# A decoder step on one core: the sample rows' attention within the steps of the prompt's head pairs

## The chip, the cores and the metric

The kernel runs on one core of a Trainium2 chip. TensorE (PE; its weight loads are PEld) multiplies, VectorE (DVE), ScalarE (ACT) and GpSimd (POOL) work beside it, SyncE (SP) issues most DMAs from its own queue. Each engine works through its instructions in order and waits at semaphores. The metric is the device time of one execution in microseconds (us).

## The reference, cut to what matters

A layer serves one prompt of 1024 tokens and 8 sample sequences with one new token each. The sample rows attend to a cache of 1024 keys and values per sequence: the last 128, every fourth of the 384 before, every sixteenth of the first 512, and the new one. Of the three branches (window, dilation) of the reference these are the positions; their shared weights are merged into one bias per head and position.

```
h = rmsnorm(x) * (1 + sc1) + sh1
q_d, k_d, v_d = parts of h @ w_in                  # 12 heads of 64
o_d = dilated_prompt(q_d, k_d, v_d) or dilated_sample(q_d, k_d, v_d, cache_k, cache_v)
x = x + g1 * (concat(o_a, o_d) @ w_o)              # o_a: a linear attention, earlier in the kernel
h = rmsnorm(x) * (1 + sc2) + sh2
x = x + g2 * moe(h)                                # router, groups, top 2 of 16 experts
y = rmsnorm(x)
```

Outputs are y for prompt and samples, the states, the prompt's keys and values and the new key and value rows of the samples.

## The kernel before, in words

The kernel is written out engine by engine, in stages that end at a barrier (stage_end). Stage 1 makes the modulation rows, the first projections and the linear attention. Stage 2 is the prompt's attention, stage 3 the sample rows', stage 4 the product with w_o, the norm and the router, stage 5 the experts, the last the sum and the norm.

Stage 2 goes through six pairs of heads (c = 0 to 5, PAIRS) and in each through eight steps, one for 128 prompt rows (a = 8c + i). In step a, PE makes the scores of step a+1 (L1914, L1918), turns q and k of the next pair in steps 3, 5, 7 and 8 (L1929), projects one or two tiles of the next pair (L1737 to L1739, in step 1 L1943 to L1948; nothing for the sixth pair's successor), in even steps multiplies the values of two steps (values, L1973 to L1990) and turns the probabilities (L2002). DVE adds the bias and takes the maximum of step a+1 (bias_max, L1372), copies q out of the turning banks (L1356), in even steps inverts the sums (L1379, the pair's first of which marks the start of a pair below) and stores the output (L1387), and copies half of the turned probabilities (L1397). ACT makes the exponentials (L1007), copies the other half (L1020), k (L972) and the projections (L992, L993), and splits the next pair's weights into a high and a low f16 half with DVE (L852, L1228). Turned tiles go through two banks by turns: PE may write one only when the copy of what stood in it two turns before is done (slot_free).

SP's queue in stage 2, pair by pair: the bias strips (L575, L577: four loads of 128 rows, from an access pattern that counts 4 x 32 overlapping rows), the weights (L558), the prompt's keys and values out (L612, L614), and the gathered v classes of the next pair back in from there (L583, L584). At its start stand two clearings of the unused rows of slot_rows, 4 MB each (L596).

Stage 3: each sample row's cache rows lie in one piece of 768 columns (12 heads). SP writes q of the 8 rows to memory (L618) and loads it back to all 128 partitions, row by row (L620), with the cache keys (L587 to L589). POOL multiplies (L743), DVE sums per head (key_sums, L1403; the first four in the last four steps of stage 2). PE turns the logits (L2037, L2038), DVE adds the bias and takes the maximum (L1436 to L1442), ACT the exponential (L1052), DVE normalises, PE turns back (L2041, L2042), multiplies the cache values (L2050, L2054), DVE masks (L1454), and PE folds the rows into mixT, the transposed input of w_o (L2061). w_o is loaded then (L646) and split (ACT L1060, DVE L1450).

Stage 4 goes through nine tiles in the order ORDER: the samples first, then eight prompt tiles (project, L2085). The samples' product (L2096) is made in four groups of partitions that are added up (L2101). route (L2121) makes the router's logits; choose and place pick the experts in four batches (BATCHES).

Of the kernel before, what the change touches and what calls it, by code (L numbers as in the profile page):

```python
# [33 lines left out]
P = 128  # L34
D = 1024
# [26 lines left out]
ORDER = (PT,) + tuple(range(PT))  # L62
BATCHES = ((PT, NT), (0, 3), (3, 6), (6, PT))
# [20 lines left out]
for _name, _w in (("ident", P), ("ones", P), ("cum_mid", P), ("cum", P), ("cum_rest", P), ("strict", P),  # L84
                  ("blk", HA * DV), ("oh", GN), ("ohs", CK + 1), ("seq8", NB), ("diag8", NB * HD),
                  ("eprio", NE), ("gprio", NG), ("thr", HALVES), ("before", NE * NE), ("srows", 1), ("addup", 33), ("ecap", NE), ("tokid", NT),
                  ("eps", 1), ("one", 1), ("head32", HD), ("quad", 4)):
    _cols[_name] = (_at, _w)
    _at += _w
# [42 lines left out]
def build(nc, x_prompt, x_sample, state_gla, cache_win_k, cache_win_v, c_prompt, c_sample, w_ada, b_ada, norm1_g,  # L132
# [24 lines left out]
    q_rows = nc.dram_tensor("q_rows", [NB, QW], F32, kind="Internal").ap()  # L157
    slot_rows = nc.dram_tensor("slot_rows", [SLOTS, D], F32, kind="Internal").ap()

    with ExitStack() as ctx:  # L160
# [207 lines left out]
        lg = V(o_sc + 1024, 192).rearrange("p (c n) -> p c n", c=2)
        selfp = V(o_sc + 1216, QW, NB)
        selfl = V(o_sc + 1984, HD, NB)  # L370
        selfd = V(o_sc + 1996, NB * HD, NB)
        srow = V(o_sc + 2092, CK + 1, NB * HD)

        n96 = NB * HD
        smask = [V(A_HT + r * QW, QW) for r in range(2)]
        pself = V(o_sc + 2541, NB, NB * HD)
        pselfT = V(o_sc + 2549, NB * HD, NB)


        a1 = A_T  # L380
        wO = [V(A_T + (6 + 2 * g) * D, 2 * D) for g in range(4)]
        wOh = [V(A_T + (14 + 2 * g) * D, D).bitcast(F16) for g in range(4)]
        wOl = [V(A_T + (15 + 2 * g) * D, D).bitcast(F16) for g in range(4)]
        assert A_T + 22 * D <= ARENA
        xr = [V(a1 + s * D, D) for s in range(2)]; a1 += 2 * D
        sqj2 = V(a1, D); a1 += D
        bcG1 = V(a1, D); a1 += D
        h2T = V(a1, D).rearrange("p (k n) -> p k n", k=KC); a1 += D
        rw = V(a1, KC * NE).rearrange("p (k n) -> p k n", k=KC); a1 += KC * NE
        assert a1 <= A_T + 6 * D  # L390
        a1 = A_T + 6 * D
        h2 = [V(a1 + s * D, D) for s in range(2)]; a1 += 2 * D
        bcA2, bcS2 = (V(a1 + i * D, D) for i in range(2)); a1 += 2 * D
# [4 lines left out]
        opart = h2[1]  # L398

        assert a1 <= A_T + 12 * D  # L400
# [35 lines left out]
        assert o_used + PIECE <= A_CONST + _cols["seq8"][0]  # L436
# [36 lines left out]
        kc_in = [sem(f"kc_in{i}") for i in range(4)]; vc_in = [sem(f"vc_in{i}") for i in range(2)]  # L473
# [26 lines left out]
        def low_made(eng, e, p):  # L500

            eng.wait_ge(plo_ok, e * PIECES + (p + 1))

# [20 lines left out]
        def _(sp):  # L524
# [20 lines left out]
            sp.dma_start(dist_far.rearrange("(h n) -> h n", h=HD), bias_far).then_inc(gout, 16)  # L545
            sp.dma_start(sS, sgla).then_inc(wG_in, 16)
# [14 lines left out]
            load_w(1, w0)  # L561
            sp.wait_ge(state_ok, 1 + PT)
# [4 lines left out]
            sp.wait_ge(gout, 16 * (HA + 3))  # L567
# [18 lines left out]
            def load_cache(dst, src, b, s_in):  # L586
                sp.dma_start(dst[:, 0], src[b, 896:1024]).then_inc(s_in, 16)  # L587
                sp.dma_start(dst[0:96, 1], src[b, 512:896].rearrange("(n r) d -> n r d", r=4)[:, 0]).then_inc(s_in, 16)
                sp.dma_start(dst[96:128, 1], src[b, 0:512].rearrange("(n r) d -> n r d", r=16)[:, 0]).then_inc(s_in, 16)  # L589
# [4 lines left out]
            sp.wait_ge(cleared, 4)  # L594
            for h in range(2):
                sp.dma_start(slot_rows[NE * P:, 512 * h:512 * h + 512].rearrange("(t p) n -> p t n", p=P),  # L596
                             zeros.unsqueeze(1).broadcast_to([P, MT - NE, 512])).then_inc(rows_zero, 16)
            for c in range(PAIRS - 1):
# [1718 lines left out]
```

## Time and profile before

| | us |
|---|---|
| median of 3 runs | 1280.56 (1275.46 to 1283.6) |
| profiled execution, its own time | 1285.93 |
| its span | 1284.3 |
| PE busy | 1062.3 (83%) |
| DVE busy | 571.6 (45%) |
| ACT busy | 496.2 (39%) |
| POOL busy | 125.7 (10%) |

The busy shares are means over stages with different limits: in slices of the span PE's share is nine tenths or more for most of stages 2, 4 and 5, and between one and six tenths around 600 us. DMA moved 231 MB at a mean of 180 GB/s.

### The profile page before, as it was taken

To read this page: it belongs to the slowest core of one execution; us is meant where nothing else is said; L and a number is where in the kernel's file an instruction comes from. 1 tells how busy PE (TensorE), PEld (TensorE's weight loads), DVE (VectorE), ACT (ScalarE), POOL (GpSimd) and SP (SyncE) were. 2 spreads that over 40 slices of the span, in tenths; PEclk is the share of its full clock that TensorE was granted. 3 is DMA by queue.
4 is the path that set the end of the run, shared out by engine and by line. 5 is a ranking of instruction groups with operands and counts; after the bars stand their busy time and mean duration, and the time that the engine had idled before them with its cause. 6 is when DMAs were issued, how large, how long until landed. Compare 5 with 4: busy or idle time off the path is not lost.

```text
span 1284.3 us, 19210 instructions
## 1 busy us (share of the span) xinstructions
PE 1062.3 (83%) x7177; PEld 591.4 (46%) x7178; DVE 571.6 (45%) x960; ACT 496.2 (39%) x836; POOL 125.7 (10%) x118
## 2 busy tenths in 40 slices
PE   4599999988999999994679993199999999999900
PEld 1255467745565655562235542044555455545400
DVE  1544343432323333336456647345446345444358
ACT  1422262342434434341232223147446446454333
POOL 0000001100000000008010013210000000100032
PEclk9699996789999999997589995599999999999955
DMA  9945410091313121049912116659978898879164
GB/s 333 337 168 211 118 47 1 13 347 48 101 30 85 41 70 49 13 125 266 272 40 96 69 50 196 245 201 381 372 260 310 272 370 300 277 266 367 47 231 181
DMA packets 128409, 231.42 MB, mean 180 GB/s; under 512 B 10491, under 2 KB 49176, under 8 KB 128183
## 3 DMA queue, kind: packets, MB, share of 16 engines
q1 hardware_dynamic: 114280, 195.01, 45.7%
q0 software_dynamic: 7168, 21.06, 4.8%
q10 hardware_dynamic: 6896, 14.45, 2.9%
q8 instruction: 44, 0.72, 0.2%
q14 instruction: 21, 0.17, 0.0%
HBM read 196.62 MB, written 33.87 MB: 179 GB/s over the span
## 4 chain that ended last, share of the span: by engine, by line
PE 72%; DMA 7%; DVE 7%; SPq 6%; ACT 4%; issue 3%; POOL 1%; DVEq 0%; POOLq 0%; ACTq 0%
PE banks L2199 9%; PE banks L2085 6%; PE banks L1737 6%; PE banks L1739 6%; PE banks L1738 6%; PE banks L2163 4%; PE banks L2165 4%; PE banks L2164 4%; PE banks L2209 3%; PE banks L2002 2%; PE banks L2222 2%; PE banks L1918 2%; DMA arena<-slot_rows,ids 1%; PE banks L2170 1%; PE banks L2121 1%
## 5 line engine op out<-in xcount | busy, mean ns | idle before, releaser
L1599 DVE SCALAR_TENSOR_TENSOR arena<-arena 128x2048 f16<-128x2048 f32 x64 | 143.8, 2288 | 103.0 <-ACT arena L1102 103.0
L1737 PE MATMUL banks<-arena 128*128 128x384 f16 (+1 forms) x472 | 156.1, 331 | 1.4 <-DVE arena L1238 1.4
L1738 PE MATMUL banks<-arena 128*128 128x384 f16 (+1 forms) x472 | 155.8, 330 | 0.0
L1739 PE MATMUL banks<-arena 128*128 128x384 f16 (+1 forms) x472 | 155.8, 330 | 0.0
L1102 ACT ACTIVATE arena<-arena 128x2048 f16<-128x2048 f32 x64 | 118.9, 1911 | 48.3 <-issue 24.0
L2199 PE MATMUL banks<-arena 128*128 128x512 f32 x256 | 113.7, 597 | 0.0
L2163 PE MATMUL banks<-arena 128*128 128x512 f16 x256 | 98.1, 383 | 2.6 <-DVE arena L1627 2.6
L2164 PE MATMUL banks<-arena 128*128 128x512 f16 x256 | 98.0, 383 | 0.0
L2165 PE MATMUL banks<-arena 128*128 128x512 f16 x256 | 98.0, 383 | 0.0
L2085 PE MATMUL banks<-arena 128*128 128x512 f16 x384 | 89.3, 395 | 0.0
L1007 ACT ACTIVATE arena<-arena 128x128 f32<-128x128 f32 (+7 forms) x96 | 53.5, 558 | 75.8 <-DVE arena L1372 75.8
L2199 PEld LDWEIGHTS banks<-arena 128*128 128x128 f32 x256 | 47.3, 190 | 55.5 <-issue 53.6
L1372 DVE CUSTOM_DVE_ANT_0 arena<-banks,arena 128x128 f32<-128x128 f32 (+7 forms) x96 | 43.6, 492 | 46.2 <-PE banks L1918 42.0
L1737 PEld LDWEIGHTS banks<-arena 128*128 128x128 f16 x472 | 46.6, 99 | 36.8 <-issue 9.1
L1739 PEld LDWEIGHTS banks<-arena 128*128 128x128 f16 x472 | 46.6, 99 | 31.9 <-issue 1.7
L2085 PEld LDWEIGHTS banks<-arena 128*128 128x128 f16 x384 | 38.7, 102 | 48.1 <-issue 7.7
L1738 PEld LDWEIGHTS banks<-arena 128*128 128x128 f16 x472 | 46.6, 99 | 29.4 <-issue 1.5
L2170 PE MATMUL banks<-arena 128*128 128x128 f32 x192 | 31.4, 281 | 34.0 <-DMA arena<-h_rows,gidx 34.0
L1397 DVE COPY arena<-banks 128x256 f32<-128x256 f32 (+3 forms) x72 | 27.2, 406 | 71.0 <-PE banks L2002 70.7
L1387 DVE TENSOR_TENSOR arena<-banks,arena 128x128 f32<-128x128 f32 x48 | 15.0, 394 | 90.5 <-ACT arena L1013 90.5
L1627 DVE TENSOR_TENSOR arena<-banks,arena 128x1024 f16<-128x1024 f32 x24 | 29.4, 1224 | 55.6 <-ACT arena L1116 55.6
L2002 PE MATMUL banks<-arena 128*128 128x128 f32 (+3 forms) x276 | 43.4, 277 | 11.8 <-ACT arena L1007 4.5
(350 smaller groups left out, 1633.7 us busy)
## 6 DMA issues: line engine op xcount, KB each, us to landing
arena<-in_moe_w_gate_dram SPq DMA_DIRECT2D x32, 1024.0 KB, 6.2
arena<-in_moe_w_up_dram SPq DMA_DIRECT2D x32, 1024.0 KB, 8.9
arena<-in_moe_w_down_dram SPq DMA_DIRECT2D x16, 2048.0 KB, 12.7
arena<-in_w_ada_dram SPq DMA_DIRECT2D x12, 2048.0 KB, 12.0
arena<-in_w_in_dram SPq DMA_DIRECT2D x18, 512.0 KB, 6.4
slot_rows<-arena SPq DMA_DIRECT2D x2, 4096.0 KB, 20.7
slot_rows<-arena ACTq DMA_DIRECT2D x32, 256.0 KB, 7.4
out_dram<-arena SPq DMA_DIRECT2D x15, 512.0 KB, 3.3
```

Of the source, the lines that this page charges most:

```text
L1007: A(p, p, ACT.Exp, scale=-1.0, bias=nmx[:, at:at + 1], accum_out=den[:, col:col + 1]).then_inc(p_ok, 1)
L1102: A(w_hi[s][p // 2][:, (p % 2) * PIECE:(p % 2 + 1) * PIECE], stage[p], ACT.Copy, scale=WS).then_inc(phi_ok, 1)
L1599: v.scalar_tensor_tensor(out=w_lo[s][p // 2][:, part], in0=stage[p], scalar=WS, in1=w_hi[s][p // 2][:, part], op0=ALU.mult, op1=ALU.subtra ...
L1737: mm(out, hTh[:, k, tok], wh(k), start=(first and k == ks[0]), stop=False)
L1738: mm(out, hTh[:, k, tok], wl(k), start=False, stop=False)
L1739: done = mm(out, hTl[:, k, tok], wh(k), start=False, stop=(last and k == ks[-1]))
L2002: last = tr(out[0:w, j * P:(j + 1) * P], p[:, o:o + w], ident)
L2085: last = mm(bank(b + h), x, w, start=(k == 0 and i == 0), stop=(k == KC - 1 and i == 2))
L2163: mm(out, xh[:, k], wh(k), start=(k == 0), stop=False)
L2164: mm(out, xh[:, k], wl(k), start=False, stop=False)
L2165: done = mm(out, xl[:, k], wh(k), start=False, stop=(k == ks[-1]))
L2199: last = mm(bank(5 + h), hidT[:, k * P:(k + 1) * P], wD[s][:, k * D + h * 512:k * D + h * 512 + 512], start=(k == 0), stop=(k == 3))
```

## The change

Stage 3 is gone. The sample rows' attention is done for one pair of heads within that pair's eight steps. The cache is loaded in slices of 128 columns (2 heads), 1 MB of keys and 1 MB of values a pair; q is written and loaded back per pair, 512 KB on 128 partitions. The bias of the samples is written to memory in stage 1 and loaded per pair, as are four of the modulation rows, whose place the slices take and which come back in the stage of w_o (by DMA in place of POOL's broadcasts). The two clearings of slot_rows stand behind the loads of the classes of pairs 1 and 2. In the pair's steps stand: key sums (DVE, step 2), logits (PE, 3), maximum (DVE, 3), exponential (ACT, 4), normalisation (DVE, 4), turns (PE, 5), probabilities (ACT, 5), values (PE, 7), mask (DVE, 7), fold and output in step 1 of the next pair. w_o is loaded in the last pair, split by ACT in its steps 2 to 5 and by DVE in 3 to 6. In the stage of w_o the samples are the fourth tile.

```diff
-ORDER = (PT,) + tuple(range(PT))
-BATCHES = ((PT, NT), (0, 3), (3, 6), (6, PT))
+ORDER = (0, 1, 2, PT, 3, 4, 5, 6, 7)
+BATCHES = ((0, 3), (PT, NT), (3, 6), (6, PT))
...
+            def load_cache(dst, src, c, s_in):
+                w = slice(c * P, (c + 1) * P)
+                sp.dma_start(dst[:, :, 0], src[:, 896:1024, w].rearrange("b s d -> s b d")).then_inc(s_in, 16)
...
+            def sample_loads(c):
+                if c >= 1:
+                    sp.wait_ge(sp_ok, 2 * c - 1)
+                sp.dma_start(sb2, samp_bias[:, 2 * c:2 * c + 2]).then_inc(sb_in, 16)
+                sq_ready(sp, c)
+                sp.dma_start(q_rows[c % 2].rearrange("(b n) -> b n", b=NB), sq[c % 2][:, 0:P]).then_inc(q_out, 16)
...
+                sp.wait_ge(q_out, 16 * (c + 1))
+                sp.dma_start(sQ.rearrange("p b n -> p (b n)"), q_rows[c % 2:c % 2 + 1].partition_broadcast(P)).then_inc(sk_in, 16)
...
+                load_cache(sV, cv, c, sv_in)
             load_strip(0)
+            load_cache(sK, ck, 0, sk_in)
...
-            for h in range(2):
-                sp.dma_start(slot_rows[NE * P:, 512 * h:512 * h + 512].rearrange("(t p) n -> p t n", p=P),
...
                 load_strip(c + 1)
+                sample_loads(c)
...
+                    if b == 1:
+                        sp.wait_ge(slog_ok, c + 1)
+                        load_cache(sK, ck, c + 1, sk_in)
...
                 load_classes(c + 1)
+                if c < 2:
+                    sp.wait_ge(cleared, 4)
+                    sp.dma_start(slot_rows[NE * P:, 512 * c:512 * c + 512].rearrange("(t p) n -> p t n", p=P),
+                                 zeros.unsqueeze(1).broadcast_to([P, MT - NE, 512])).then_inc(rows_zero, 16)
+            sample_loads(PAIRS - 1)
+            for g in range(4):
...
+                sp.dma_start(wO[g].rearrange("p (k n) -> p k n", k=2), w_o_v[:, 2 * g:2 * g + 2]).then_inc(wO_in[g], 16)
...
+            for c in range(PAIRS):
+                pool.wait_ge(sk_in, 64 * (c + 1))
+                nc.gpsimd.tensor_tensor(sK, sK, sQ.unsqueeze(2).broadcast_to([P, NB, 2, P]), ALU.mult).then_inc(sprod, 1)
...
+                if i == 4:
+                    sample_exp(c)
...
+                if i == 5:
+                    sample_probs(c)
+                if c == PAIRS - 1 and 2 <= i < 6:
+                    high_wO(i - 2)
...
-                if a >= STEPS - 4:
-                    key_sums(a - (STEPS - 4))
+                if i == 1 and c >= 1:
+                    sample_out(c - 1)
+                if i == 2:
+                    key_sums(c)
+                if i == 3:
+                    sample_max(c)
+                if i == 4:
+                    sample_norm(c)
+                if i == 7:
+                    sample_mask(c)
+                if c == PAIRS - 1 and 3 <= i < 7:
+                    low_wO(i - 3)
...
+            def sample_values(c):
+                pe.wait_ge(sexp_ok, 2 * c + 2)
+                pe.wait_ge(sv_in, 48 * (c + 1))
+                for r in range(2):
+                    at = S6 + r * P
+                    for j in range(2):
+                        for g in range(4):
+                            mm(banks[32 * g:32 * g + 32, at:at + P], spZ[:, j, 4 * r + g], sV[:, 4 * r + g, j], start=(j == 0), stop=False,
...
+                if i == 3:
+                    pe.wait_ge(fin_ok, a // 2)
+                    sample_logits(c)
```

SP's queue at the border between the first and the second pair shows where q stands. The first two rows are the loads of the classes of the next pair, then come the strips (dist_bias, dist_far), the weights and the keys out. Before:

```order
L583 DMA arena<-out_dram 128x4x128 [waits v_out0]
L584 DMA arena<-out_dram 64x4x128
L575 DMA arena<-dist_bias 128x1x256 [waits s_read]
L577 DMA arena<-dist_far 128x1x192
L575 DMA arena<-dist_bias 128x1x256
L577 DMA arena<-dist_far 128x1x192
L558 DMA arena<-in_w_in_dram 128x8x128 [waits wlo_ok]
L558 DMA arena<-in_w_in_dram 128x8x128 x2
L612 DMA out_dram<-arena 128x2x128 [waits qkv_ok] x4
```

Now the clearing (slot_rows), and behind the strips the bias of the samples, the q write (q_rows as target), the two new rows and the load of q on all partitions:

```order
L585 DMA arena<-out_dram 128x4x128 [waits v_out1]
L586 DMA arena<-out_dram 64x4x128
L640 DMA slot_rows<-arena 128x16x512 [waits cleared]
L577 DMA arena<-dist_bias 128x1x256 [waits s_read]
L579 DMA arena<-dist_far 128x1x192
L577 DMA arena<-dist_bias 128x1x256
L579 DMA arena<-dist_far 128x1x192
L597 DMA arena<-samp_bias 16x1x257 [waits sp_ok]
L599 DMA q_rows<-arena 8x128 [waits qkv_ok]
L603 DMA out_dram<-arena 8x128 [waits new_out]
L604 DMA out_dram<-arena 8x128
L606 DMA arena<-q_rows 128x1024 [waits q_out]
```

The q write stands behind a 4 MB clearing and four strips, and its load behind it.

DVE in the third step of the second pair and at the start of the fourth. The first two rows are copies of turned probabilities, the ISA rows bias and maximum of the step that follows. Before:

```order
L1397 COPY arena<-banks 128x2x128 [waits o_ps,sl_ps]
L1397 COPY arena<-banks 32x128
L1372 ISA arena<-banks,arena 128x352 [waits s_ps,sl_ps]
L1372 ISA arena 128x1
L1372 ISA arena<-banks,arena 128x352 [waits s_ps,sl_ps]
L1372 ISA arena 128x1
L1356 TENSOR_SCALAR arena<-banks 128x128 [waits sl_ps]
```

Now the key sums (TENSOR_REDUCE, 8 rows x 2 blocks x 2 heads) and three small ops on the new keys stand between, the first behind POOL's product (sprod):

```order
L1415 COPY arena<-banks 128x2x128 [waits o_ps,sl_ps]
L1415 COPY arena<-banks 32x128
L1423 TENSOR_REDUCE arena<-arena 128x8x2x2 [waits sam_ps,sprod]
L1427 TENSOR_TENSOR arena<-arena 8x128 [waits qkv_ok]
L1428 TENSOR_REDUCE arena<-arena 8x2 [waits dve_link]
L1429 TENSOR_TENSOR arena<-arena 8x16 [waits dve_link]
L1390 ISA arena<-banks,arena 128x352 [waits s_ps,sl_ps]
L1390 ISA arena 128x1
L1390 ISA arena<-banks,arena 128x352 [waits s_ps,sl_ps]
L1390 ISA arena 128x1
L1374 TENSOR_SCALAR arena<-banks 128x128 [waits sl_ps]
```

The bias and the maximum moved behind a wait for POOL.

DVE at the split of w_o. Before, in the stage of the sample rows, behind the mask (banks, 128x768):

```order
L1444 RECIPROCAL arena<-arena 96x1 [waits sexp_ok]
L1445 TENSOR_SCALAR arena<-arena 96x257 [waits dve_link]
L1446 TENSOR_TENSOR arena<-arena 96x8 [waits dve_link]
L1454 TENSOR_TENSOR arena<-banks,arena 128x768 [waits sam_ps]
L1450 SCALAR_TENSOR_TENSOR arena<-arena 128x2048 [waits whi_ok]
L1454 TENSOR_TENSOR arena<-banks,arena 128x768 [waits sam_ps]
L1450 SCALAR_TENSOR_TENSOR arena<-arena 128x2048 [waits whi_ok] x3
```

Now a low half (SCALAR_TENSOR_TENSOR, 128x2048) stands in each of four steps of the last pair, here the fourth and fifth:

```order
L1440 TENSOR_SCALAR arena<-arena 16x1 [waits dve_link]
L1462 SCALAR_TENSOR_TENSOR arena<-arena 128x2048 [waits whi_ok]
L1397 RECIPROCAL arena<-arena 128x4 [waits sl_ps,p_ok]
L1390 ISA arena<-banks,arena 128x384 [waits s_ps,sl_ps]
L1390 ISA arena 128x1
L1390 ISA arena<-banks,arena 128x384 [waits s_ps,sl_ps]
L1390 ISA arena 128x1
L1405 TENSOR_TENSOR arena<-banks,arena 128x4x32 [waits ts_act,o_ps]
L1405 TENSOR_TENSOR arena<-banks,arena 128x4x32
L1415 COPY arena<-banks 128x2x128 [waits o_ps,sl_ps]
L1415 COPY arena<-banks 96x128
```

The inverse, the maximum and the copies of the fifth step moved behind a low half, which waits for ACT's high half (whi_ok).

## Rows read from the trace of the kernel before

**Rows 1.** Windows: us, busy PE, PEld, DVE, ACT, POOL, PEclk, DMA share, GB/s.
```profile
385.00:445.00 60.00, 58.47 (x550) 35.81 (x550) 19.70 (x67) 24.26 (x78) 0.00 (x0) 1.00 0.23 60
...
561.00:597.00 36.00, 28.67 (x372) 18.30 (x368) 21.33 (x62) 15.41 (x49) 18.52 (x7) 0.95 0.94 249
...
597.00:649.00 52.00, 23.61 (x127) 9.07 (x127) 26.78 (x27) 10.19 (x11) 9.63 (x4) 0.52 0.86 237
...
657.00:762.00 105.00, 98.00 (x519) 52.48 (x519) 60.40 (x121) 32.07 (x45) 9.26 (x10) 0.95 0.19 66
```

**Rows 2.** Chain that ended last, around the sample rows: start us, us, what.
```profile
559.24 0.18 PE banks L1739
...
569.73 7.65 DMA arena<-q_rows
...
657.07 5.07 PE banks L2085 x23
```

**Rows 3.** Timeline of PE, sample rows: start us, us, engine, line, operation.
```profile
625.87 1.94 PE L2050 MATMUL banks<-arena 128*32 128x256 f32 x16
...
627.74 1.04 PE L2054 MATMUL banks<-arena 8*12 8x256 f32 x8
...
638.98 5.28 PE L2061 MATMUL banks<-arena 128*128 128x4 f32 x24
...
655.19 1.88 PE L2101 MATMUL banks<-arena 128*8 128x512 f32 x4 [1.13 <-ACT arena L1073]
```

**Rows 4.** Timeline of SP's queue, first pair and third.
```profile
264.72 6.88 SPq L596 DMA_DIRECT2D slot_rows<-arena  x2
...
271.71 11.82 SPq L583 DMA_DIRECT2D arena<-out_dram  x1
...
386.98 0.56 SPq L575 DMA_DIRECT2D arena<-dist_bias  x1
```

**Rows 5.** DMA view, 269.5 to 287.5 (clearing), 328.2 to 331.2 (strips).
```profile
DMA packets 3523, 7.22 MB, mean 401 GB/s; under 512 B 16, under 2 KB 16, under 8 KB 3519
...
DMA packets 244, 0.22 MB, mean 74 GB/s; under 512 B 7, under 2 KB 243, under 8 KB 243
```

**Rows 6.** Timeline of PE: pairs 0 and 2, turns and wait for classes.
```profile
283.82 0.82 PE L2002 MATMUL banks<-arena 128*64 128x128 f32 x6
...
293.01 1.09 PE L1973 MATMUL banks<-arena 128*64 128x256 f32 x12 [3.13 <-DMA arena<-out_dram]
...
407.44 0.82 PE L2002 MATMUL banks<-arena 128*64 128x128 f32 x6
```

**Rows 7.** Timeline of DVE in the third pair.
```profile
382.77 0.17 DVE L1379 RECIPROCAL arena<-arena 128x4 f32<-128x4 f32 x1
...
404.15 0.48 DVE L1356 TENSOR_SCALAR arena<-banks 128x128 f32<-128x128 f32 x2
```

**Rows 8.** DMA view, 560 to 600: load of classes, mean rate.
```profile
arena<-out_dram SPq DMA_DIRECT2D x1, 256.0 KB, 3.7
...
DMA packets 5418, 9.82 MB, mean 246 GB/s; under 512 B 529, under 2 KB 2577, under 8 KB 5414
```

**Rows 9.** Timeline of SP, DVE and POOL from the last pair on.
```profile
566.28 0.49 SPq L618 DMA_DIRECT2D q_rows<-arena  x1
...
572.00 0.61 DVE L1397 COPY arena<-banks 128x256 f32<-128x256 f32 x2
...
580.95 1.75 DVE L1403 TENSOR_REDUCE arena<-arena 128x24 f32<-128x1536 f32 x1 [1.17 <-POOL arena L743]
...
591.75 3.44 POOL L743 TENSOR_TENSOR arena<-arena 128x1536 f32<-128x1536 f32 x1 [0.60 <-DMA arena<-q_rows]
...
596.24 0.62 DVE L1387 TENSOR_TENSOR arena<-banks,arena 128x128 f32<-128x128 f32 x2 [1.64 <-ACT arena L1013]
...
640.00 6.68 DVE L1450 SCALAR_TENSOR_TENSOR arena<-arena 128x2048 f16<-128x2048 f32 x3
```

**Rows 10.** Windows again: the clock behind a wait of PE.
```profile
260.90:267.70 6.80, 4.48 (x29) 2.12 (x30) 3.48 (x10) 4.77 (x11) 0.00 (x0) 0.50 0.94 265
```

More of the change, by code:

```diff
@@ L381, in build @@
[L381 to L384, printed above, removed]
+        n16 = 2 * NB
+        a2 = A_MOD
+        sK = V(a2, 2048).rearrange("p (b j n) -> p b j n", b=NB, j=2); a2 += 2048
+        sV = V(a2, 2048).rearrange("p (b j n) -> p b j n", b=NB, j=2); a2 += 2048
+        sQ = V(a2, D).rearrange("p (b n) -> p b n", b=NB); a2 += D
@@ new lines, in build @@
+        sq = [V(a2 + s * 384, 384, NB) for s in range(2)]; a2 += 2 * 384
+        spZ = V(a2, 512).rearrange("p (j b n) -> p j b n", j=2, b=NB); a2 += 512
+        lg = V(a2, 2 * n16).rearrange("p (j n) -> p j n", j=2); a2 += 2 * n16
+        srow = V(a2, CK + 1, n16); a2 += CK + 3
+        selfp, selfl, selfd = V(a2, P, NB), V(a2 + P, 2, NB), V(a2 + P + 2, n16, NB); a2 += P + 2 + n16
+        pself, pselfT = V(a2, NB, n16), V(a2 + NB, n16, NB); a2 += NB + n16
+        smask = V(a2, 2 * P); a2 += 2 * P
@@ L385, in build @@
+        assert a2 <= A_F
+        sb2 = V(o_sbias, CK + 1, n16)
+        st2 = [V(o_stat + i, 1, n16) for i in range(4)]
+        S6 = 3328
+        wO = [V(A_F + 2 * g * D, 2 * D) for g in range(4)]
+        wOh = [V(A_T + 2 * g * D, D).bitcast(F16) for g in range(4)]
+        wOl = [V(A_T + (2 * g + 1) * D, D).bitcast(F16) for g in range(4)]
+        assert A_T + KC * 768 + 2 * D == A_T + 8 * D
+        a1 = A_T + 8 * D
         xr = [V(a1 + s * D, D) for s in range(2)]; a1 += 2 * D
         sqj2 = V(a1, D); a1 += D
-        bcG1 = V(a1, D); a1 += D
@@ L472, in build @@
         hT_hi = sem("hT_hi")
-        kc_in = [sem(f"kc_in{i}") for i in range(4)]; vc_in = [sem(f"vc_in{i}") for i in range(2)]
+        sk_in = sem("sk_in"); sv_in = sem("sv_in"); q_out = sem("q_out"); sb_in = sem("sb_in"); new_out = sem("new_out"); sfin_ok = sem("sfin_ok")
+        mod_in = sem("mod_in")
         self_ok = sem("self_ok"); slog_ok = sem("slog_ok"); sprod = sem("sprod")
@@ L1088, in _ @@
                     high_mix(s + 2)
+                if s + 1 == PS:
+                    act.wait_ge(part_ps, 1)
+                    b = 1024 * (PS % 2)
+                    A(opart, banks[:, b:b + D], ACT.Copy).then_inc(part_ok, 1)
                 if t == PT - 1:
@@ new lines, in sample_max @@
+            def sample_max(c):
+                dve.wait_ge(sam_ps, 4 * c + 1)
+                dve.wait_ge(sb_in, 16 * (c + 1))
+                lk.done(v.scalar_tensor_tensor(out=srow[:, 0:CK], in0=banks[0:n16, S6:S6 + CK], scalar=DH ** -0.5, in1=sb2[:, 0:CK],
+                                               op0=ALU.mult, op1=ALU.add), wait=False)
+                lk.done(v.scalar_tensor_tensor(out=srow[:, CK:CK + 1], in0=banks[0:n16, 3072:3073], scalar=DH ** -0.5,
+                                               in1=sb2[:, CK:CK + 1], op0=ALU.mult, op1=ALU.add))
+                lk.done(v.tensor_reduce(st2[0], srow, AX_X, ALU.max))
+                v.tensor_scalar(st2[1], st2[0], -1.0, None, ALU.mult).then_inc(sp_ok, 1)
@@ new lines, in sample_norm, with sample_mask @@
+            def sample_norm(c):
+                dve.wait_ge(sexp_ok, 2 * c + 1)
+                lk.done(v.reciprocal(st2[3], st2[2]))
+                lk.done(v.tensor_scalar(srow, srow, st2[3], None, ALU.mult))
+                v.tensor_tensor(pself, srow[:, CK:CK + 1].broadcast_to([n16, NB]), C("seq2", n16), ALU.mult).then_inc(sp_ok, 1)
+            def sample_mask(c):
+                dve.wait_ge(sam_ps, 4 * c + 3)
+                for r in range(2):
+                    last = v.tensor_tensor(smask[:, r * P:(r + 1) * P].rearrange("p (h d) -> p h d", h=2),
+                                           banks[:, S6 + r * P:S6 + (r + 1) * P].rearrange("p (h d) -> p h d", h=2),
+                                           C("head32").unsqueeze(2).broadcast_to([P, 2, DH]), ALU.mult)
+                last.then_inc(smask_ok, 1)
@@ L1405, in _, with sample_out, low_wO @@
+            def sample_out(c):
+                dve.wait_ge(sam_ps, 4 * c + 4)
+                v.tensor_copy(mixT[:, c + 2, S:TOK], banks[:, S6:S6 + NB]).then_inc(sfin_ok, 1)
+            def low_wO(g):
+                dve.wait_ge(whi_ok, 2 * PAIRS + 2 + (g + 1))
+                v.scalar_tensor_tensor(out=wOl[g], in0=wO[g], scalar=WS, in1=wOh[g], op0=ALU.mult, op1=ALU.subtract).then_inc(wlo_ok, 1)
             for b in range(4):
@@ L1471, in _ @@
             low_mix(0)
-            lk.done(v.memset(banks[:, 2048:2048 + D], 0.0), wait=False)
+            low_mix(1)
             lk.done(v.tensor_tensor(sel8, ident[:, 0:NB], ident[:, 32:32 + NB], ALU.add))
```

365 lines of the change are left out of this document (165 added, 200 removed).

## The prediction, made before the changed kernel was run

> **What bounds the kernel now.** I read the windows by stage first, then the chain of waits between two of them, then the timelines of SP, PE and DVE in one pair, then the DMA view. In a middle pair TensorE is busy 58.5 of 60 us, DVE 19.7 and ACT 24.3 [rows 1]: the prompt attention is bound by PE, and whatever is put on PE there is paid in full. Behind it lie 52 us in which PE is busy 23.6 at half clock [rows 1]; these are the sample rows' attention and the split of w_o. From PE's last projection for the sixth pair (559.42) to its first product with w_o for prompt rows (657.07) pass 97.6 us [rows 2]. The change takes on this stretch and pays for it in the six pairs. All sums are against the profiled execution, 1285.9 us, which lies 5.3 above the median of 1280.6; I carry the difference over to the median.
>
> **The last pair, and what is saved.** In the new order DVE does the key sums of pair 5 behind its copies of the pair's third step, which end at 572.6 [rows 9]. They need the product of POOL, and that needs the q broadcast. SP gets to the q write at about 566.9 (566.28 as now, and one issue for the bias [rows 9]); 3.45 us later, as now [rows 2, 9], it issues the broadcast, 570.3; a 256 KB load lands 3.7 us after its issue [rows 8], I take 3.9 for 512 KB. POOL multiplies 2048 columns for 1536 now: 3.44 x 4/3 = 4.6 us [rows 9], done at 578.8. DVE then sums 2048 columns, 1.75 x 4/3 = 2.3, and does three ops on 8 rows, about 1.0: free at 582.1, some 6 us of waiting and 3.3 of work late. What the pair still had to do from 572.6 ended at 596.9 [rows 9]; without the four key sums of 1.75 and some waits that is about 17.5 us. To it come on DVE four low halves of w_o of 2.23 (6.68 for three [rows 9]), 8.9, and maximum, normalisation and mask, about 2.9. DVE, ACT and PE wait for each other in every step there (the low half waits for ACT's high half, the copies behind it for PE), so I add these up and hide none: 582.1 + 17.5 + 8.9 + 2.9 = 611.4. If all of it hid in DVE's waits it were 599.6; if ACT's waits for w_o came on top, some 618. The halves of the mixed rows then take 2.6, and PE, idle for a third of the pair, runs partly at half clock: +3. First product with w_o at 617, **40 us earlier** (33 to 52). The products of the sample rows with w_o, inside the 97.6 us now, come back in the PE-bound stretch: 48 products in groups of four, at full clock 12 x 0.22 = 2.6, and 1.9 for adding up [rows 3]: **+4.5**.
>
> **PE's new work in pairs 0 to 4.** Per pair 24 products of 128 columns in groups of four. At half clock 256 columns took 1.94 for 16 and 1.04 for 8 [rows 3]; half the columns at twice the clock is a quarter, 0.75. Five small turns and a one-column product, about 0.2 each (0.22 for such weights at half clock [rows 3]) 1.0 in all with the two folds, and four places at which PE stops for a semaphore, 0.17 each. That is 2.4 a pair, between 1.6 and 4: **+12** (8 to 20). The new ops of ACT (1.5 us a pair) lie in its free 35 us.
>
> **The new wait in pairs 0 to 4: q behind the transfers of SP's queue.** DVE's key sums stand in the third step, ahead of the bias maximum and the q copy that free the slot for PE's turns of the fourth. In the third pair PE comes to these turns at 407.44 [rows 6], 24.7 us behind the pair's first reciprocal at 382.77 (T [rows 7]). DVE has the slot free 4.8 us after POOL ends (2.3 + 1.0, the maximum 1.0, the copy 0.48 [rows 7]). So POOL may end at T+19.9; later than that PE waits, one for one.
>
> When does POOL end? SP now issues, in this order, the v classes, for pairs 1 and 2 a 4 MB clearing of slot_rows, four bias strips, bias, q write, two outputs, then it waits for the q write and issues the broadcast. The queue serves in order: the class load issued at 271.71 behind two such clearings held SP for 11.8 us, and PE waited 3.1 us for it at 293.01 [rows 4, 6]. A clearing moves at 401 GB/s [rows 5], 10.5 us for 4.2 MB. The strips, 512 rows, move at 81 packets a us (244 in 3 us, 74 GB/s [rows 5]), so 6.3 us a pair; the clearing had 195 packets a us (3523 in 18), so the strips seem to use a few engines only. The q write has eight rows and counts as landed with its last, so I let it wait for the strips too; B has the other case.
> The Trainium skill (DMA: Bandwidth & Descriptors, How many engines) says that a copy runs on the largest number of engines, up to 16, that divides the slowest dimensions of both sides, and on the lowest-numbered of them: four for a strip, whose source counts 4 x 32 rows, eight for the q write, four of them the strips' own. The trace agrees for the strips. By this rule the q write waits for the strips.
>
> Pairs 3 and 4: strips issued from T+4.2 (386.98 [rows 4]), on the way some 1.7 later (an estimate, half of the 3.7 of the load above), moved by T+12.2; write seen T+13.1, broadcast issued 13.7, landed 17.4, POOL T+22: PE waits about 2 us. Pairs 1 and 2: everything 10.5 later, POOL T+32.4, 12.4 us of waiting each. Pair 0 has no clearing any more, but 1 MB of keys in front; at the 246 GB/s of the cache loads [rows 8] +4.3. The classes that landed at 292.8 come 20.9 (two clearings) earlier and 4.3 later, 276.2; strips 282.5, q seen 283.4, broadcast 287.7, POOL 292.3, slot free 297.1 against PE at 283.82 [rows 6]: 13.3, and the 3.1 of waiting for classes is gone: +10.2. Sum 10.2 + 24.8 + 4 = **+39**; if nothing of it happened, -3. A wait of that length also lowers the clock: after 4.5 us of idling 6.8 us ran at 0.50 [rows 10]; I put 2 us to each of the three, **+6**.
>
> The rest of the edits: order of the tiles, batches and reloads of the modulation rows are the same work in another place, with 12 us of PE products (48 x 0.22 [rows 2, 3] per tile) ahead of the first use of the broadcast rows; 98 of 105 us there is PE [rows 1]. One more small DMA in the first stage: under 0.5. I put both at nothing.
>
> **Sum**: -40 + 4.5 + 12 + 39 + 6 = +21.5, 1307 for a profiled execution, **1302** for the median.
>
> **Rivals.**
> A. As above, 1302, own range 1290 to 1314. For it: the class load that waited out the clearings. Chance 0.58.
> B. The q write runs past the strips, but not past the clearing, so that only the broadcast is held, by the strips' engines. Then the broadcast lands 1.2 behind the strips and POOL ends some 4 us earlier: 8.6 of waiting in pairs 1 and 2, 9.3 - 3.1 in pair 0, nothing in 3 and 4: -40 + 4.5 + 12 + 23.4 + 5 = +5, 1286. For it: the strips leave most of the engines free [rows 5]. Chance 0.15. By the skill's rule above it would not happen.
> C. The other side: the broadcast is in time in all pairs, because SP's transfers overlap more than I think or the clearing is drained before. Then PE's waits fall away, and with them the wait for classes: -40 + 4.5 + 12 - 3 = -26.5, **1254**. It decides where POOL ends before T+20. Against it: one class load that stood 20 us behind 8 MB. Chance 0.15.
> D. The last pair hides the w_o split and the sample ops under its waits (it ends near 600 and not 611), with the waits of A: 12 less, 1290. For it: DVE is busy 21.3 of 36 us there now [rows 1]. Chance 0.12.
>
> **Numbers.** A measurement here can tell about 1%, 12.8 us, from no change: under 1267.8 is faster, over 1293.4 slower. C is faster nearly always, B seldom: 0.18. B, most of D and the low end of A are the same: 0.27. The rest, 0.55, is slower. The range takes A and its upper bounds (waits for w_o in the last pair, PE ops at 4 us a pair), B and D and reaches half way into C: 1260 to 1320. The likeliest case's own is 1290 to 1314.
>
> **What would show it.** In the new profile DVE's largest idle groups should be ahead of the key sums, released by POOL, about 10 us in each of the first three pairs and 2 in the next two; POOL's products should wait for the load from q_rows, and that should be issued some 10 us later in pairs 1 and 2 than in 3 and 4, counted from the pair's first reciprocal. Middle pairs should last about 76, 76, 64 and 64 us from reciprocal to reciprocal, for 59.4 now. From the last pair's start to the first product with w_o should pass about 58 us. I am wrong if POOL's products end before the DVE copies of the third step, or if the last pair is over in 40 us.

## The result, and the profile after

The changed kernel takes 1297.28 us (median of 4 runs, 1293.24 to 1300.88) against 1280.63 of the kernel before: ratio 1.0104, 95% interval 1.0064 to 1.0145. It is slower by 1.0%, 4.7 us below the forecast of 1302 and within the likeliest case's own range. The profiled executions differ by 14.9 us (spans 1299.2 and 1284.3); the sum of the prediction had 21.5.

The windows of the kernel before, cut from one pair's first reciprocal to the next; the fifth row runs from the sixth pair's start to the first product of prompt rows with w_o, the sixth on to the first expert. Columns as in [rows 1].

```profile
321.74:382.77 61.03, 59.51 (x544) 35.90 (x540) 19.40 (x67) 23.64 (x73) 0.00 (x0) 0.97 0.22 58
382.77:442.16 59.39, 57.86 (x544) 35.34 (x540) 19.51 (x68) 23.64 (x73) 0.00 (x0) 1.00 0.23 60
442.16:501.50 59.34, 57.81 (x544) 35.33 (x540) 19.36 (x67) 23.64 (x73) 0.00 (x0) 1.00 0.23 60
501.50:560.92 59.42, 57.90 (x545) 35.33 (x540) 19.43 (x67) 23.65 (x73) 0.00 (x0) 1.00 0.12 33
560.92:657.00 96.08, 58.94 (x551) 29.21 (x547) 49.52 (x92) 26.62 (x61) 31.72 (x14) 0.70 0.84 227
657.00:828.20 171.20, 117.25 (x617) 65.72 (x617) 98.44 (x234) 46.58 (x60) 27.73 (x22) 0.82 0.35 115
```

The same stretches of the changed kernel:

```profile
332.77:408.00 75.23, 63.07 (x601) 38.29 (x599) 24.51 (x82) 24.32 (x77) 4.49 (x1) 0.91 0.45 139
408.00:483.14 75.14, 64.77 (x601) 38.84 (x599) 24.41 (x81) 24.25 (x77) 4.50 (x1) 0.91 0.44 138
483.14:546.76 63.62, 62.11 (x601) 37.89 (x599) 24.27 (x81) 24.36 (x77) 4.53 (x1) 0.97 0.35 98
546.76:609.57 62.81, 60.75 (x601) 37.21 (x599) 24.34 (x81) 24.25 (x77) 4.54 (x1) 1.00 0.27 73
609.57:655.76 46.19, 33.69 (x429) 21.68 (x428) 29.49 (x78) 24.29 (x58) 4.75 (x2) 0.87 0.41 146
655.76:843.13 187.37, 129.11 (x668) 69.80 (x669) 99.01 (x242) 46.94 (x61) 27.05 (x20) 0.79 0.36 120
```

The pairs carry what was forecast (75, 75, 64 and 63 us for 76, 76, 64 and 64). The serial stretch of 96 us is 46 long, which gives back 50; and the stage of w_o, for which 4.5 us were forecast, takes 16 us more. Behind it both need the same 456.1 us to the end.

TensorE's timeline in the changed kernel shows the waits in the first three pairs, each at the turns of the fourth step, which [rows 6] had without one (brackets: us of idling and who ended it). The last row, in the sixth pair, waits for the key sums' small ops themselves:

```profile
292.54 1.53 PE L2047 MATMUL banks<-arena 128*64 128x128 f32 x6 [8.77 <-DVE arena L1374]
...
367.96 1.46 PE L2047 MATMUL banks<-arena 128*64 128x128 f32 x6 [10.65 <-DVE arena L1374]
...
443.08 1.53 PE L2047 MATMUL banks<-arena 128*64 128x128 f32 x6 [8.86 <-DVE arena L1374]
...
627.15 0.58 PE L2060 MATMUL banks<-arena 128*16 128x128 f32 x2 [5.05 <-DVE arena L1429]
```

L1374 is the copy of q that stands behind the key sums. DVE's timeline names their releaser: POOL, for 9.3, 11.1 and 9.4 us, and in pair 3 nobody.

```profile
288.08 2.29 DVE L1423 TENSOR_REDUCE arena<-arena 128x32 f32<-128x2048 f32 x1 [9.26 <-POOL arena L748]
...
363.41 2.29 DVE L1423 TENSOR_REDUCE arena<-arena 128x32 f32<-128x2048 f32 x1 [11.05 <-POOL arena L748]
...
438.62 2.29 DVE L1423 TENSOR_REDUCE arena<-arena 128x32 f32<-128x2048 f32 x1 [9.35 <-POOL arena L748]
...
504.34 2.26 DVE L1423 TENSOR_REDUCE arena<-arena 128x32 f32<-128x2048 f32 x1
```

POOL in turn waits for the load from q_rows, here in pair 1:

```profile
358.88 4.49 POOL L748 TENSOR_TENSOR arena<-arena 128x2048 f32<-128x2048 f32 x1 [70.83 <-DMA arena<-q_rows]
```

SP's timeline at the start of pair 1 (with clearing, from 332.77) and of pair 3 (without, from 483.14), in the second column how long SP was held by the issue:

```profile
334.73 0.60 SPq L640 DMA_DIRECT2D slot_rows<-arena  x1
335.37 4.39 SPq L577 DMA_DIRECT2D arena<-dist_bias  x1
339.81 2.70 SPq L579 DMA_DIRECT2D arena<-dist_far  x1
342.56 2.68 SPq L577 DMA_DIRECT2D arena<-dist_bias  x1
345.28 1.22 SPq L579 DMA_DIRECT2D arena<-dist_far  x1
346.54 3.20 SPq L597 DMA_DIRECT2D arena<-samp_bias  x1
349.78 0.47 SPq L599 DMA_DIRECT2D q_rows<-arena  x1
...
354.70 0.36 SPq L606 DMA_DIRECT2D arena<-q_rows  x1
...
485.08 0.56 SPq L577 DMA_DIRECT2D arena<-dist_bias  x1
...
488.42 0.51 SPq L599 DMA_DIRECT2D q_rows<-arena  x1
...
494.11 0.36 SPq L606 DMA_DIRECT2D arena<-q_rows  x1
...
613.47 0.46 SPq L599 DMA_DIRECT2D q_rows<-arena  x1
...
615.61 0.35 SPq L606 DMA_DIRECT2D arena<-q_rows  x1
```

Counted from the pair's start the broadcast is issued after 21.9 us with the clearing and after 11.0 without. The clearing does not only pass ahead of q: SP itself is held at the issues behind it, 14.4 us from the first strip to the q write, where pair 3 needs 3.3. Behind strips the q write is seen 5.7 us after its issue in pair 3 (4.9 to 6.5 in pairs 0 to 4), in the sixth pair, which loads none, after 2.1.

### The profile page after: what moved, and what is told of

Its sections match the earlier page's. It is cut to its first block, busy times and chain, and to the rows that moved or that the text cites. A ratio compares the mean times of both kernels' runs of the same rounds, so it can differ in the third digit from the quotient of the medians.

```text
span 1299.2 us, 19807 instructions
## 1 busy us (share of the span) xinstructions
PE 1071.8 (82%) x7404; PEld 597.8 (46%) x7405; DVE 576.8 (44%) x1022; ACT 497.9 (38%) x855; POOL 119.7 (9%) x112
## 4 chain that ended last, share of the span: by engine, by line
PE 63%; DVE 8%; DMA 8%; issue 7%; SPq 6%; ACT 3%; POOL 2%; POOLq 1%; DVEq 0%; ACTq 0%
PE banks L2269 9%; PE banks L1770 5%; PE banks L1771 5%; PE banks L1772 5%; PE banks L2146 4%; PE banks L2233 4%; PE banks L2235 4%; PE banks L2234 4%; PE banks L2279 3%; PE banks L2292 2%; DMA q_rows<-arena 2%; PE banks L2047 2%; DMA arena<-slot_rows,ids 1%; POOL arena L748 1%; DMA arena<-q_rows 1%
## 5 line engine op out<-in xcount | busy, mean ns | idle before, releaser
L1631 DVE SCALAR_TENSOR_TENSOR arena<-arena 128x2048 f16<-128x2048 f32 x64 | 143.8, 2288 | 102.9 <-ACT arena L1120 102.9
L1770 PE MATMUL banks<-arena 128*128 128x384 f16 (+1 forms) x472 | 158.3, 335 | 1.4 <-DVE arena L1256 1.4
L1771 PE MATMUL banks<-arena 128*128 128x384 f16 (+1 forms) x472 | 157.7, 334 | 0.0
L1772 PE MATMUL banks<-arena 128*128 128x384 f16 (+1 forms) x472 | 157.5, 334 | 0.0
L2146 PE MATMUL banks<-arena 128*128 128x512 f16 x384 | 91.2, 401 | 1.8 <-DVE arena L1500 1.8
L2047 PE MATMUL banks<-arena 128*128 128x128 f32 (+3 forms) x276 | 45.6, 287 | 43.7 <-DVE arena L1374 28.6
L748 POOL TENSOR_TENSOR arena<-arena 128x2048 f32<-128x2048 f32 x6 | 27.1, 4514 | 344.1 <-DMA arena<-q_rows 344.1
L2047 PEld LDWEIGHTS banks<-arena 128*128 128x128 f32 (+3 forms) x276 | 30.2, 138 | 58.2 <-ACT arena L1030 39.3
## 6 DMA issues: line engine op xcount, KB each, us to landing
arena<-in_moe_w_down_dram SPq DMA_DIRECT2D x16, 2048.0 KB, 12.4
```

Source lines behind the costliest of these rows:

```text
L1631: v.scalar_tensor_tensor(out=w_lo[s][p // 2][:, part], in0=stage[p], scalar=WS, in1=w_hi[s][p // 2][:, part], op0=ALU.mult, op1=ALU.subtra ...
L1770: mm(out, hTh[:, k, tok], wh(k), start=(first and k == ks[0]), stop=False)
L1771: mm(out, hTh[:, k, tok], wl(k), start=False, stop=False)
L1772: done = mm(out, hTl[:, k, tok], wh(k), start=False, stop=(last and k == ks[-1]))
L2047: last = tr(out[0:w, j * P:(j + 1) * P], p[:, o:o + w], ident)
L2146: last = mm(bank(b + h), x, w, start=(k == 0 and i == 0), stop=(k == KC - 1 and i == 2))
```

## Experiments

Ratios are to the kernel before on the same chip, with 95% intervals; the changed kernel stands at 1.0104.

**The clearing behind q.** In the loop over the pairs:

```diff
                 load_strip(c + 1)
                 sample_loads(c)
+                if 1 <= c < 3:
+                    sp.wait_ge(cleared, 4)
+                    sp.dma_start(slot_rows[NE * P:, 512 * (c - 1):512 * c].rearrange("(t p) n -> p t n", p=P),
+                                 zeros.unsqueeze(1).broadcast_to([P, MT - NE, 512])).then_inc(rows_zero, 16)
...
                 load_classes(c + 1)
-                if c < 2:
-                    sp.wait_ge(cleared, 4)
-                    sp.dma_start(slot_rows[NE * P:, 512 * c:512 * c + 512].rearrange("(t p) n -> p t n", p=P),
-                                 zeros.unsqueeze(1).broadcast_to([P, MT - NE, 512])).then_inc(rows_zero, 16)
```

> The changed kernel with one edit: the two clearings of slot_rows stand behind the sample loads of pairs 1 and 2 (q write, broadcast, cache values) and no longer ahead of the strips and of q. Theory (the clearing in SP's queue keeps the strips, the q write and so the broadcast back): pairs 1 and 2 last as pairs 3 and 4 do, 63.6 us for 75.2, so 23 us less, about 1274; pair 0 keeps its 75. Rival (the delay is the strips and the way of q through memory, the clearing moves beside them): under 3 us less, 1294 or more. Rival (the clearing collides with whatever it stands beside, here the weights and the keys out): pairs 1 and 2 lose half of it again, about 1285.

1275.01 us, 0.9928 (0.9895 to 0.9960). Windows of pairs 1 and 2:

```profile
331.23:394.84 63.61, 62.10 (x601) 37.89 (x599) 24.34 (x81) 24.36 (x77) 4.53 (x1) 0.97 0.53 164
394.84:457.15 62.31, 60.59 (x601) 37.24 (x599) 24.37 (x81) 24.25 (x77) 4.54 (x1) 1.00 0.52 166
```

They are as long as pairs 3 and 4, and SP issues the broadcast 10.7 us after the pair's start (341.95). Pair 0 keeps its wait (9.02). The clearing's place alone makes the kernel slower than before instead of faster.

**q ahead of everything.** The write and the load of q become two functions; the write goes behind the values of the pair before, the load behind the classes:

```diff
             load_strip(0)
+            write_q(0)
             load_cache(sK, ck, 0, sk_in)
...
                     load_classes(0)
+                    load_q(0)
...
                 sp.dma_start(vp_v[:, :, (c + 1) * P:(c + 2) * P], vb[(c + 1) % 2]).then_inc(v_out[(c + 1) % 2], 16)
+                write_q(c + 1)
                 sp.wait_ge(v_out[(c + 1) % 2], 16 * (c // 2 + 1))
                 load_classes(c + 1)
+                load_q(c + 1)
```

> The changed kernel with q written right behind the values of the pair before and loaded back right behind the classes, in every pair ahead of clearing and strips (in pair 0 behind the first strips and ahead of the cache keys). Theory: POOL is done before the third step in every pair; the waits of PE of 8.8, 10.7 and 8.9 us go, with the half clock behind them, and DVE's waits in pair 4 and in the last pair (0.8 and 3.1): pair 0 10 us shorter, pairs 1 and 2 11.6 each, the last 3: 36 us less, about 1261. Rival (something else than q binds the third step, as POOL's product beside DVE or the cache keys): under 10 us less, 1287 or more.

1264.64 us, 0.9851 (0.9791 to 0.9910). Windows of the five pairs 1 to 5, the last up to the first product with w_o:

```profile
323.94:385.90 61.96, 60.45 (x601) 37.32 (x599) 24.44 (x82) 24.36 (x77) 4.54 (x1) 1.00 0.55 169
385.90:447.85 61.95, 60.44 (x601) 37.34 (x599) 24.38 (x82) 24.37 (x77) 4.53 (x1) 1.00 0.57 167
447.85:509.80 61.95, 60.44 (x601) 37.33 (x599) 24.25 (x82) 24.36 (x77) 4.53 (x1) 1.00 0.37 101
509.80:573.38 63.58, 62.07 (x601) 37.80 (x599) 24.26 (x82) 24.37 (x77) 4.51 (x1) 0.97 0.27 72
573.38:620.55 47.17, 33.78 (x429) 21.84 (x428) 29.49 (x78) 24.41 (x58) 4.75 (x2) 0.84 0.44 143
```

DVE waits for POOL no more in pairs 1 to 4, and 0.9 us in pair 0, which is 10 us shorter. The pairs with nothing in the way show the price of PE's new work by itself: 60.44 us busy for 57.86, 2.6 a pair. The 3 us forecast for the last pair did not come: DVE still waits 2.9 us for POOL there.

**q behind the clearing, ahead of the strips.** As the last, but write and load go behind the clearing, at the end of the loop's body:

```diff
                                  zeros.unsqueeze(1).broadcast_to([P, MT - NE, 512])).then_inc(rows_zero, 16)
+                write_q(c + 1)
+                load_q(c + 1)
```

> As the kernel with q first, but in pairs 1 and 2 the q write and the broadcast stand behind the clearing, still ahead of the strips. Theory (both hold q back, the clearing by its 10.5 us, the strips by some 6): in pairs 1 and 2 a wait of 3 to 4 us stays of the 9 to 11, pairs of 67; pair 0 and the last as with q first: 27 us less than the changed kernel, about 1270. Rival (the clearing alone holds q back): pairs 1 and 2 stay at 75, 13 us less, 1284. Rival (the strips alone): as with q first, 1261.

1270.77 us, 0.9900 (0.9868 to 0.9931). Pairs 1 and 2, then the waits of PE in them (timeline):

```profile
328.82:398.19 69.37, 62.88 (x601) 38.23 (x599) 24.50 (x81) 24.32 (x77) 4.50 (x1) 0.95 0.49 151
398.19:463.81 65.62, 62.39 (x601) 37.74 (x599) 24.39 (x82) 24.25 (x77) 4.54 (x1) 0.97 0.51 158
```

```profile
358.35 1.46 PE L2055 MATMUL banks<-arena 128*64 128x128 f32 x6 [4.98 <-DVE arena L1382]
...
425.87 0.49 PE L2055 MATMUL banks<-arena 128*64 128x128 f32 x3 [1.50 <-DVE arena L1382]
```

5.0 and 1.5 us of waiting, 3.2 on average. The three runs and the changed kernel are the corners of a square: in pairs 1 and 2, with clearing and strips ahead of q, PE waits 10.7 and 8.9 us, with the clearing alone 5.0 and 1.5, with the strips alone nowhere (0.5 and 1.0 in pairs 3 and 4 of that run), with neither nowhere. The waits do not add up, but the delays of the broadcast nearly do: counted from the pair's start it is issued after 3.9 us with neither, after 10.7 and 10.9 with the strips, after 16.5 and 15.1 with the clearing, after 21.9 and 21.8 with both. The strips' 7 us use up the time that PE can spare; beside them nearly all of the clearing's 11 is waited out. That the strips hold the small q write (rival B had it pass them) is seen in the 5.7 us against 2.1 above. By the Trainium skill (DMA: Bandwidth & Descriptors, How many engines) both use the lowest-numbered engines, the strips four and the q write eight; these two numbers agree with that, and so does the DMA share while strips and q write pass, 0.29 from 488.50 to 494.10 and 0.21 from 350.50 to 354.70, where four of 16 would be 0.25. The row that the prediction had, 81 packets a us of 195, did not show four by itself.

**The split of w_o behind the last pair.**

```diff
-                if c == PAIRS - 1 and 2 <= i < 6:
-                    high_wO(i - 2)
             store_spread(STEPS // 2 - 1)
+            for g in range(4):
+                high_wO(g)
...
-                if c == PAIRS - 1 and 3 <= i < 7:
-                    low_wO(i - 3)
...
             store_out(STEPS // 2 - 1)
+            for g in range(4):
+                low_wO(g)
```

> The changed kernel with the split of w_o into halves taken out of the last pair's steps and put behind the last output (ACT's four high halves, DVE's four low ones), loads as they are. By the sum of the prediction the four low halves lie openly in the last pair (8.9 us), and behind it ACT and DVE need about 11 for them: 2 us more, 1299. Rival (the pair hides them in waits): 11 us more, 1308.

1302.97 us, 1.0166 (1.0113 to 1.0219). Windows from the sixth pair's start to its last reciprocal, and from there to the first product with w_o:

```profile
608.47:645.34 36.87, 29.75 (x373) 18.44 (x371) 19.18 (x69) 14.93 (x51) 4.52 (x1) 0.86 0.49 171
645.34:661.91 16.57, 3.77 (x56) 3.16 (x56) 10.97 (x10) 9.58 (x7) 0.22 (x1) 0.71 0.08 24
```

In the changed kernel the first of them (609.57 to 649.20) takes 39.6 and the second 6.6. So the halves of w_o cost 2.8 us within the pair, not 8.9, and 10.0 behind it: 7.2 longer, between the two theories and nearer to the rival, since two thirds are hidden: within the pair DVE is idle 12.2 us of 39.6 with the low halves and 17.7 of 36.9 without them.

**The clearing moved in the kernel before.** One part of the change alone, with the clearing of half c behind load_classes(c + 1):

```diff
-            sp.wait_ge(cleared, 4)
-            for h in range(2):
-                sp.dma_start(slot_rows[NE * P:, 512 * h:512 * h + 512].rearrange("(t p) n -> p t n", p=P),
-                             zeros.unsqueeze(1).broadcast_to([P, MT - NE, 512])).then_inc(rows_zero, 16)
...
                 load_classes(c + 1)
+                if c < 2:
+                    sp.wait_ge(cleared, 4)
+                    sp.dma_start(slot_rows[NE * P:, 512 * c:512 * c + 512].rearrange("(t p) n -> p t n", p=P),
+                                 zeros.unsqueeze(1).broadcast_to([P, MT - NE, 512])).then_inc(rows_zero, 16)
```

> The kernel before with one part of the change alone: the two clearings of slot_rows moved behind the loads of the classes of pairs 1 and 2. Theory (the place of the clearing costs only because q now stands behind it; here only bias strips stand there, needed a third of a pair later): PE's wait of 3.1 us for the classes goes, 1278, ratio 0.998; PE waits nowhere in pairs 1 and 2. Rival (the clearing at that place delays the strips or classes enough to hold DVE's bias by itself): 10 us or more above 1281, ratio 1.008 or more.

1277.76 us, 0.9955 (0.9926 to 0.9984). In its trace PE's wait of 3.1 us for the classes is gone, and in pairs 1 and 2 PE stops for nothing that it did not stop for before. The place that costs the changed kernel 23 us costs nothing where q doesn't stand behind it.

**Counting one tile later.** On PE (and on DVE place(0), choose(1) and place(1) each one normed later):

```diff
             route(3)
-            count(0)
             project(5)
             route(4)
-            count(1)
+            count(0)
             project(6)
             route(5)
+            count(1)
```

> The changed kernel with the choice's counting one tile later on PE (the first two count products behind the next project and route) and the placing behind the next normed on DVE. Theory (in the stage of w_o PE waits 2.7 and 1.2 us for DVE's choice, since the first batch has three tiles): 4 us less, ratio 1.007 to the kernel before. Rival (DVE is late there in any order, the wait turns up at the next tile's product): no difference, 1.010.

1292.52 us, 1.0072 (1.0043 to 1.0100). PE in the stage of w_o, first in the changed kernel, from its first product to the last batch's count:

```profile
655.76 23.28 PE L2146 MATMUL banks<-arena 128*128 128x512 f16 x96 [1.81 <-DVE arena L1500]
...
697.23 4.44 PE L2158 MATMUL banks<-arena 128*32 128x512 f16 x48
...
706.26 3.58 PE L2166 MATMUL banks<-arena 128*8 128x512 f32 x4
...
725.51 0.66 PE L2197 MATMUL banks<-arena 128*128 128x48 f32 x2 [2.74 <-DVE arena L1578]
726.39 11.76 PE L2146 MATMUL banks<-arena 128*128 128x512 f16 x48
...
743.31 0.61 PE L2197 MATMUL banks<-arena 128*128 128x16 f32 x2 [1.21 <-DVE arena L1576]
744.19 13.07 PE L2146 MATMUL banks<-arena 128*128 128x512 f16 x48
...
807.45 0.64 PE L2197 MATMUL banks<-arena 128*128 128x32 f32 x2 [6.41 <-DVE arena L1578]
```

With the counting later the window of this stretch is

```profile
660.23:804.94 144.71, 126.10 (x664) 67.93 (x664) 81.82 (x205) 43.11 (x59) 14.14 (x14) 0.88 0.31 93
```

144.7 us for 151.7: the two waits (4.0) are gone (0.5 at another place), the products of the prompt rows take 89.8 us in all for 91.2, the count products run at full clock (0.9 less), and a wait for DVE at the last tile is 2.45 us for 4.07. This last 1.6 is not owed to the counting alone: the kernel before has 4.07 there too. The time fell by about 4 us; its interval overlaps that of the changed kernel, so the 7 rest on the traces, here and in the last experiment.

**Samples first in the stage of w_o.** ORDER and BATCHES as before, with the calls on PE, DVE and ACT in the order of the kernel before:

```diff
-ORDER = (0, 1, 2, PT, 3, 4, 5, 6, 7)
-BATCHES = ((0, 3), (PT, NT), (3, 6), (6, PT))
+ORDER = (PT,) + tuple(range(PT))
+BATCHES = ((PT, NT), (0, 3), (3, 6), (6, PT))
```

> The changed kernel with the order of the tiles and batches of the kernel before (samples first in the stage of w_o). Theory (of the 16 us by which the stretch from the first product of prompt rows with w_o to the first expert got longer, 8 are the samples' products, which any order has, and 4 the waits for the choice): the waits of 2.7 and 1.2 us go, and about 3 us come ahead of the first product, where the fold of the last pair, its copy, the halves and the partial sums are passed one by one: 0 to 2 us less, ratio 1.009. Rival (the order itself is what costs the 12 us): 10 us less, 1.002.

1297.26 us, 1.0103 (1.0050 to 1.0155): no difference in time. The window from its first product, now the samples', to the last count:

```profile
656.66:799.46 142.80, 123.28 (x664) 66.56 (x664) 81.45 (x200) 43.79 (x59) 13.79 (x14) 0.89 0.30 92
```

142.8 us, 8.9 below the changed kernel; in the kernel before the same stretch (649.28 to 793.11) took 143.8. The first product comes 49.2 us after the last pair's start (607.49), for 46.2. So beside what the counting costs the order itself costs about 2 us in this stretch, less than the 3 that come ahead of it, and the theory's 0 to 2 us fit the times. The traces have 5.9 us less; that this doesn't show in the times stays open, as these runs spread over 16 us and the profiled one, 1292.44, is among the shorter of them.

**q first and counting later together**, both edits as above.

> The changed kernel with q first in every pair and the counting one tile later, both edits together. Theory: 33 us for q as measured (ratio 0.985) and 4 for the counting, 0.982, about 1260. Rival (the counting brings nothing): 0.985, 1264.

1252.17 us, 0.9759 (0.9710 to 0.9808): faster than both kernels, 31 us below the one before on the same chip (1283.55) and 8 below the theory. In its trace the pairs 1 to 4 take 61.95 us each, and the stretch from the first product with w_o (620.69) to the last count 144.6, for 151.7 (620.55 to 772.26) with q first alone. So the trace shows the 7 us of the counting a second time; why the times fell by some 5 us more than that is open.

## Why the prediction was right, and where two terms were off

All against the profiled executions; the rows are rounded.

| stretch | forecast | measured |
|---|---|---|
| pair 0, from PE's first turns (262.70 before, 261.88 now) | +14.6 | +11.9 |
| pair 1 | +16.8 | +14.2 |
| pair 2 | +16.8 | +15.8 |
| pairs 3 and 4 | +8.8 | +7.7 |
| last pair to first w_o product of prompt rows | -40 | -49.9 |
| stage of w_o | +4.5 | +16.2 |
| rest | 0 | -0.9 |
| sum | +21.5 | +14.9 |

**The wait for q: right, in place, cause and size.** The chain was q write behind clearing and strips, broadcast, POOL, key sums, bias maximum and q copy, PE's turns. Every link has its row above; PE waits 8.8, 10.7 and 8.9 us for 10.2 + 3.1, 12.4 and 12.4 forecast, and the runs with the clearing behind q and with q first remove it, where the theory said and by what it said (23 and 36 us forecast below the changed kernel; by the ratios 23 and 32 measured). The estimates were 4.5, 1.7 and 3.5 us high. POOL ended earlier than forecast: in pair 0 at 288.05, not 292.3, in pairs 1 and 2 30.6 us after the start, not 32.4, and in pair 3 after 19.7, not 22, so that PE didn't wait there. In pair 2 PE also came to the turns later, 26.2 us after the pair's start for 24.5 in pair 1. What I had put as transfers that pass one after the other is in part SP being held at the issue of the strips, which the order of the queue can't tell from the other.

**PE's new work: right.** 2.6 us a pair for 2.4, seen where nothing waits. Half clock behind the waits also: the two pairs ran at 0.91 of the clock for 1.00, and PE's busy time rose by 2.6 and 4.3 us over the 60.44 of an undisturbed pair, where 2 were forecast.

**The last pair: right mechanism, 10 us too dear.** Of the 10, 3.9 are the start of the bias copies behind the key sums (17.3 us after the pair's start, 626.85, for 21.2): SP came to the q write 2.1 us earlier. The other 6.1 are the halves of w_o, which I added up openly at 8.9 and which cost 2.8. That was rival D's mechanism, at half its price; "DVE, ACT and PE wait for each other in every step" was too strict, since DVE's waits took most of the halves in (17.7 us of idling without them, 12.2 with them). The prediction named 40 us as a sign that it was wrong here; the pair's last output ended 43.7 us after its start (653.24), where 50.5 were forecast.

**The stage of w_o: the step that failed.** The prediction put the order of the tiles and batches among "the rest of the edits" and at nothing. That was wrong. I priced its DMAs and its rows, and not that the first batch now has three tiles and that its count stands ahead of the next product: PE stops for DVE's choice, 2.7 and 1.2 us, 4.0 in all, and the run with the counting later removes both.

The samples' products took 4.44 us for 48 and 3.58 for the adding up, 8.0 in all, where I had 2.6 and 1.9. I had priced them at full clock, and the windows show that they didn't get it. In the changed kernel, first the 48, then the adding up:

```profile
697.23:701.67 4.44, 4.44 (x50) 1.65 (x50) 3.90 (x4) 1.10 (x2) 0.00 (x0) 0.62 0.16 65
706.26:709.84 3.58, 3.58 (x6) 0.44 (x6) 0.00 (x0) 0.21 (x1) 0.00 (x0) 0.50 0.00 0
```

The adding up in the kernel before [rows 3]:

```profile
655.19:657.07 1.88, 1.88 (x5) 0.34 (x6) 0.00 (x0) 0.00 (x0) 1.88 (x3) 1.00 0.00 0
```

At full clock 4.44 x 0.62 and 3.58 x 0.50 would be 2.8 and 1.8 us, the two prices that I had (an estimate from these rows). So the 3.5 us are the half clock and not the products. The clock fell about 1 us into the 48, at 698.2; before them PE had done eight turns (1.04 us), waited 1.1 us and done 16 products of 16 columns. In the run with the split of w_o behind the last pair the 48 are as slow (4.46 at 0.62) and the adding up runs at full clock again, in 1.88 us.

The 4.2 that are left are in the main the clock too: the products of the prompt rows take 91.2 us in all for 89.2 in the kernel before, the count products behind the two waits 0.9 us more, the router's products behind the samples' 0.6. The last 0.7 no run here took apart. So of the miss of 11.7 some 4 are waits for the choice and some 7 are half clock behind waits and small products.

The two misses, -9.9 and +11.7, nearly cancel; the sum is closer than its terms deserve.

## What to carry to other kernels

A small write that goes out and comes back through memory takes its time from what stands ahead of it in its queue: issue it as soon as its data are there, and put bulk without a reader behind it. A large gain at one place (50 us) can be given back by one wait that stands in the path of the bound engine three times; read which op of an in-order engine stands ahead of the one the bound engine needs. When a batch of small ops moves to another place, price the stop of the engine that asks for its result, not only the ops. When TensorE's work moves behind small products or a wait, price it at the clock of such rows, not at full clock.

## What the runs showed of the hardware

An issue on SP can hold SP for long behind a large transfer: the same four strip issues took 2.3 us in pair 3 and 11.0 behind a 4 MB transfer. That the queue was full is the likely reason, which no run here shows by itself.

Products in four groups of partitions cost a group of four no more than one full-width product at the same clock: with the samples first 48 of them took 5.29 us at a granted clock of 0.50, 0.44 us a group. A full-width product took 0.22 us at full clock (48 in 10.53), so 0.44 at half (an estimate). The 4.44 us in the changed kernel are 0.37 a group at a mean clock of 0.62.

The granted clock fell to half while PE was busy: within that row of the changed kernel it was 0.99 from 697.23 to 698.20 and 0.50 from 698.20 to 700.20, with no wait of PE between.
